# v's projection moves from the main tiles into the spectral stage of a hybrid encoder layer

## The edit

The values of all tiles are projected in the spectral stage. There the order of the products is turned round: x is scaled by the norm to bf16 (`dve_xb`), TensorE transposes it, v (`pe_V`) and the folded projection (`pe_proj`) are made from the same transposed tile, and the row DFT (`pe_G`) comes last, as one matmul on the evicted projection. v goes to DRAM (`vd`) and is loaded back by tile in the main stage (`sp_vr`). The transposes of the first four main tiles, and those of FT and abT of the first tile, are made by TensorE. The merge-gate weights of all six halves are loaded at pairs 5, 13, ... 45 of the spectral stage; before, three of them were issued at pairs 62, 65 and 66 and three after the stage.

```diff
-GM_OFF = 2432
-OFF = dict(gf=0, q=384, k=768, v=1152, gna=1536, qca=1920, gca=2176)
+GM_OFF = 2048
+OFF = dict(gf=0, q=384, k=768, gna=1152, qca=1536, gca=1792)
...
+    vd = nc.dram_tensor("vd", [16384, 384], BF16).ap()
...
+        Wv = at('Wv', o_M + 81856, [128, 8, 384], BF16)
+        WVS = at('wvs', o_L, [128, 8, 384], F32)
...
         def pe_T(pe, u):
-            v = u // 2
-            pe.wait_ge(a_cb, v + 1)
-            pe.wait_ge(a_f1, u + 1)
-            W(pe, a_ht, 2 * u - 2)
-            for h in range(2):
-                for c in range(4):
-                    mm = pe.matmul(bk[2 * (u % 2) + h][:, c * 128:(c + 1) * 128], lhsT=XB[v % 2][:, u % 2, (4 * h + c) * 128:(4 * h + c + 1) * 128], rhs=F1S[u % 4], start=True, stop=True)
-                mm.then_inc(a_T, 1)
+            pe.wait_ge(a_cb, u + 1)
+            W(pe, a_ht, u - 1)
+            for k in range(8):
+                mm = pe.transpose(out=bkT[u % 2][:, k, :], in_=XB[u % 3][:, k * 128:(k + 1) * 128], identity=ident)
+            mm.then_inc(a_T, 1)
+
+        def pe_V(pe, u):
+            a = NPJ[u]
+            pe.wait_ge(a_ht, u + 1)
+            if a == 0:
+                pe.wait_ge(s_wv, 8)
+                pe.wait_ge(p_we, 16)
+            W(pe, a_ve, a)
+            for k in range(8):
+                mm = pe.matmul(bk[4][:, 0:384], lhsT=HS[u % 2][:, k, :], rhs=Wv[:, k, :], start=(k == 0), stop=(k == 7))
+            mm.then_inc(a_v, 1)
         def pe_proj(pe, u):
             a = NPJ[u]
-            pe.wait_ge(a_ht, 2 * u + 2)
-            W(pe, a_d, a - 1)
-            if a == 0:
-                pe.wait_ge(p_we, 16)
+            W(pe, a_u, a - 1)
             for k in range(8):
-                mm = pe.matmul(bk[4 + a % 2][:, 0:392], lhsT=HS[u % 2][:, k, :], rhs=Wp[:, k, :], start=(k == 0), stop=(k == 7))
+                mm = pe.matmul(bk[2 + a % 2][:, 0:392], lhsT=HS[u % 2][:, k, :], rhs=Wp[:, k, :], start=(k == 0), stop=(k == 7))
             mm.then_inc(a_pj, 1)
...
+        def pe_G(pe, u):
+            a = NPJ[u]
+            pe.wait_ge(a_u, a + 1)
+            W(pe, a_d, a)
+            pe.wait_ge(s_f1, 32)
+            pe.matmul(bk[5][:, 0:392], lhsT=F1['p' if u < 64 else 's'], rhs=US[a % 2], start=True, stop=True).then_inc(a_g, 1)
...
+        def pe_Tp(pe, f):
+            pe.wait_ge(m_xn, f + 1)
+            if f < 2:
+                pe.wait_ge(a_ht, NTILE - 1 + f)
+            else:
+                pe.wait_ge(m_hp[f % 2], 1)
+            for k in range(8):
+                mm = pe.transpose(out=bkT[f % 2][:, k, :], in_=XQ[f][:, k * 128:(k + 1) * 128], identity=ident)
+            mm.then_inc(m_tp, 1)
...
                     pe_T(pe, u + 1)
+                else:
+                    pe_Tp(pe, 0)
+                if not IS_MEM[u]:
+                    pe_V(pe, u)
+                if u >= 1 and not IS_MEM[u - 1]:
+                    pe_G(pe, u - 1)
+                if u == NTILE - 1:
+                    pe_Tp(pe, 1)
...
+            pe_Tp(pe, 2)
+            pe_G(pe, NTILE - 1)
+            pe_Tp(pe, 3)
...
+        def act_v(act, u):
+            a = NPJ[u]
+            w = a // 2
+            act.wait_ge(a_v, a + 1)
+            W(act, s_vs[w % 4], 16 * (w // 4))
+            act.activation(out=VS[w % 4][:, a % 2, :], in_=bk[4][:, 0:384], func=AF.Copy).then_inc(a_ve, 1)
+
+        def v_store(act, w):
+            act.wait_ge(a_ve, 2 * w + 2)
+            c0 = 2 * (w % 32)
+            act.dma_start(out=vd_c['ps'[w // 32]][:, c0:c0 + 2, :], in_=VS[w % 4]).then_inc(s_vs[w % 4], 16)
...
-            act.wait_ge(a_pj, a + 1)
+            act.wait_ge(a_g, a + 1)
             W(act, s_gs[w % 3], 16 * (w // 3))
-            act.activation(out=GS[w % 3][:, a % 2, :], in_=bk[4 + a % 2][:, 0:392], func=AF.Copy).then_inc(a_d, 1)
+            act.activation(out=GS[w % 3][:, a % 2, :], in_=bk[5][:, 0:392], func=AF.Copy).then_inc(a_d, 1)
...
+            act.dma_start(out=WVS, in_=w_in[:, 1536:1920].rearrange("(k p) n -> p k n", p=128)).then_inc(s_wvs, 16)
...
+                if u >= 1 and not IS_MEM[u - 1] and u % 2 == 0:
+                    v_store(act, NPJ[u - 1] // 2)
+                if u >= 2 and not IS_MEM[u - 2] and u % 2:
+                    g_store(act, NPJ[u - 2] // 2)
...
-        def dve_cast(dve, v):
-            dve.wait_ge(s_x[v % 4], 16 * (v // 4 + 1))
-            W(dve, a_T, 4 * v - 4)
-            dve.tensor_copy(out=XB[v % 2], in_=X2[v % 4]).then_inc(a_cb, 1)
-
-        def dve_f1(dve, u):
+        def dve_xb(dve, u):
             v = u // 2
             dve.wait_ge(a_rs, v + 1)
-            W(dve, a_T, 2 * u - 6)
-            dve.tensor_scalar(out=F1S[u % 4], in0=F1[TAB(u)], scalar1=SA[v % 4][:, u % 2:u % 2 + 1], scalar2=None, op0=ALU.mult).then_inc(a_f1, 1)
+            W(dve, a_T, u - 2)
+            dve.tensor_scalar(out=XB[u % 3], in0=X2[v % 4][:, u % 2, :], scalar1=SA[v % 4][:, u % 2:u % 2 + 1], scalar2=None, op0=ALU.mult).then_inc(a_cb, 1)
         def dve_H(dve, u):
-            W(dve, a_pj, NPJ[u - 1] if u >= 1 else 0)
-            for h in range(2):
-                dve.wait_ge(a_T, 2 * u + h + 1)
-                src = bk[2 * (u % 2) + h].rearrange("p (k t) -> p k t", k=4)
-                if IS_MEM[u]:
-                    mi = (u - 64) // 2
-                    if mi == 2:
-                        dve.wait_ge(k_pe, 4)
-                    dve.tensor_tensor(out=MT[mi % 2][:, 4 * h:4 * h + 4, (u % 2) * 128:(u % 2) * 128 + 128], in0=src, in1=gmm_t[:, 4 * h:4 * h + 4].unsqueeze(2).broadcast_to([128, 4, 128]), op=ALU.mult).then_inc(a_ht, 1)
-                else:
-                    dve.tensor_copy(out=HS[u % 2][:, 4 * h:4 * h + 4, :], in_=src).then_inc(a_ht, 1)
+            dve.wait_ge(a_T, u + 1)
+            if IS_MEM[u]:
+                mi = (u - 64) // 2
+                if mi == 2:
+                    dve.wait_ge(k_pe, 4)
+                dve.tensor_tensor(out=MT[mi % 2][:, :, (u % 2) * 128:(u % 2) * 128 + 128], in0=bkT[u % 2], in1=gmm_t.unsqueeze(2).broadcast_to([128, 8, 128]), op=ALU.mult).then_inc(a_ht, 1)
+            else:
+                W(dve, a_pj, NPJ[u - 1] if u >= 1 else 0)
+                dve.tensor_copy(out=HS[u % 2], in_=bkT[u % 2]).then_inc(a_ht, 1)
+
+        def dve_u(dve, u):
+            a = NPJ[u]
+            dve.wait_ge(a_pj, a + 1)
+            W(dve, a_g, a - 1)
+            dve.tensor_copy(out=US[a % 2], in_=bk[2 + a % 2][:, 0:392]).then_inc(a_u, 1)
+
+        def dve_hp(dve, f):
+            dve.wait_ge(m_tp, f + 1)
+            dve.tensor_copy(out=HT[f], in_=bkT[f % 2]).then_inc(m_hp[f % 2], 1)
...
-                pool.dma_start(out=Win[k][:, 0:GM_OFF], in_=w_in[k * 128:(k + 1) * 128, 384:384 + GM_OFF]).then_inc(s_win, 16)
+                pool.dma_start(out=Win[k][:, 0:1152], in_=w_in[k * 128:(k + 1) * 128, 384:1536]).then_inc(s_win, 16)
+                pool.dma_start(out=Win[k][:, 1152:GM_OFF], in_=w_in[k * 128:(k + 1) * 128, 1920:2816]).then_inc(s_win, 16)
...
-            if v == 62:
-                pool_gate_weights(pool, 0)
-            if v == 64:
+            if v % 8 == 5 and v < 53:
+                pool_gate_weights(pool, v // 8)
+            if v == 66:
                 pool.dma_start(out=Wf, in_=w_f.rearrange("(k p) n -> p k n", p=128)).then_inc(s_wb[0], 16)
-            if v == 65:
-                pool_gate_weights(pool, 1)
-            if v == 66:
-                pool_gate_weights(pool, 2)
...
-            pool.wait_ge(m_hp[2], 16)
-            pool.wait_ge(m_hp[3], 16)
-            pool.dma_start(out=Wn, in_=w_n.rearrange("(k p) n -> p k n", p=128)).then_inc(s_wb[1], 16)
-            pool_gate_weights(pool, 3)
-            pool_gate_weights(pool, 4)
-            pool.wait_ge(m_hp[0], 16)
-            pool.wait_ge(m_hp[1], 16)
-            pool.dma_start(out=Wc, in_=w_c.rearrange("(k p) n -> p k n", p=128)).then_inc(s_wb[2], 16)
...
-            for k, name in (('p', 'f1_p'), ('s', 'f1_s'), ('m', 'ident')):
-                sp.dma_start(out=F1[k], in_=cst[name][:, :]).then_inc(s_f1, 16)
+            for i in range(2):
+                sp.wait_ge(s_wf1[i], 16)
+            sp.wait_ge(s_wvs, 16)
...
-                pe.wait_ge(m_ft, 16 * (i + 1))
+                if i == 0:
+                    pe.wait_ge(m_ft0, 1)
+                W(pe, m_ft, 16 * i)
                 a_, w_, nkc = FT, Wf, 3
             else:
-                pe.wait_ge(m_abt, 16 * (i + 1))
+                if i == 0:
+                    pe.wait_ge(m_ab0, 1)
+                W(pe, m_abt, 16 * i)
...
-                pe_branch(pe, i, 2)
+                if i == 0:
+                    pe.wait_ge(m_abn, 1)
+                    pe.wait_ge(m_abc, 1)
+                    for kc in range(5):
+                        mm = pe.transpose(out=bkt[BX][:, kc * 128:(kc + 1) * 128], in_=AB[:, kc * 128:(kc + 1) * 128], identity=ident)
+                    mm.then_inc(m_p0, 1)
+                else:
+                    pe_branch(pe, i, 2)
...
                     pe.wait_ge(m_e, e_b(n, 'n0'))
```

(161 more changed lines are left out.)

29 lines of the change are left out of this document (15 added, 14 removed).

## The program it belongs to

```python
h = rmsnorm(x, g_norm)
z = h @ w_in                                       # 1024 -> 5888
u_f, gate_f, qkv_na, gate_na, q_ca, gate_ca, g_merge = split(z)   # 384, 384, 1152, 384, 256, 256, 3072
y_f  = (Re(FFT2(u_f over positions, 96 channels of each group)) * silu(gate_f)) @ w_f_out
y_na = (neighbourhood_attention(q, k, v, rpb) * silu(gate_na)) @ w_na_out    # 6 heads x 64
y_ca = (cross_attention(q_ca, 256 memory tokens) * silu(gate_ca)) @ w_ca_out # 4 heads x 64
merged = sigmoid(gm0) * y_f + sigmoid(gm1) * y_na + sigmoid(gm2) * y_ca
out = rmsnorm(x + merged @ w_out, g_final)
```

## Where the time went without the edit

| | |
|---|---|
| median of 3 runs | 4145.51 us (4133.93 to 4452.38) |
| the profiled execution: its time, its span | 4136.42 us, 4134.7 us |
| PE, DVE, ACT busy | 3943.6 us (95%), 2542.5 us (61%), 1877.0 us (45%) |
| chain that ended last | PE 87%, DMA 7%, DVE 2% |
| chain, at 429.07 us | 17.87 us DMA hT<-xq |
| chain, at 467.94 us | 11.57 us DMA FT<-fb |
| chain, at 483.18 us | 13.40 us DMA abT<-ab |
| x<-xp, x<-xs loads | 32 and 32, 1024 KB each, 11.1 and 15.4 us to landing |

### One profiled run, no edit

The page is one execution under the profiler, slowest core; times in us unless marked ns, Lnnn a source line. Parts: engine busy times, 40 slices in busy tenths (PEclk is TensorE's granted clock), DMA queues, the critical chain, the costliest instruction groups (busy, mean ns, idle before and its releaser), DMA issues.

```text
span 4134.7 us, 102920 instructions; the slowest of 8 cores (4116.6 to 4134.7 us)
## 1 busy us (share of the span) xinstructions
PE 3943.6 (95%) x34880; PEld 2330.3 (56%) x34880; DVE 2542.5 (61%) x4641; ACT 1877.0 (45%) x3796; POOL 343.6 (8%) x596
## 2 busy tenths in 40 slices
PE   6776699999999999999999999999999999999998
PEld 4443455555555555555555555555555555555554
DVE  6766356666666666666656666656666666666664
ACT  5545244444444444444444444444444444444442
POOL 2212300000000000000000000000000000000000
PEclk9988899999999999999999999999999999999999
DMA  8999944443443444434434334334334334334332
GB/s 237 282 274 300 161 104 100 94 107 88 109 98 89 107 95 102 104 91 106 91 82 97 89 83 96 85 85 94 84 88 94 84 91 92 82 93 91 80 83 60
DMA packets 571511, 462.58 MB, mean 112 GB/s; under 512 B 461504, under 2 KB 504704, under 8 KB 562432
## 3 DMA queue, kind: packets, MB, share of 16 engines
q1 hardware_dynamic: 525952, 352.02, 37.7%
q0 software_dynamic: 31088, 84.70, 7.3%
q10 hardware_dynamic: 13968, 19.27, 1.3%
HBM read 279.19 MB, written 93.59 MB: 90 GB/s over the span
## 4 chain that ended last, share of the span: by engine, by line
PE 87%; DMA 7%; DVE 2%; issue 2%; ACT 1%; POOL 1%; SPq 1%; DVEq 0%; ACTq 0%; POOLq 0%
PE ps L781 46%; PE ps L787 11%; PE ps L812 10%; PE ps L840 10%; PE ps L956 3%; PE ps L822 3%; DMA gc<-gd_p 2%; DMA gd_p<-gs 2%; PE ps L387 1%; DMA abT<-ab 1%; PE ps L862 1%; PE ps L835 1%; DMA Wf<-w_in 1%; PE ps L432 1%; ACT junk L511 0%
## 5 line engine op out<-in xcount | busy, mean ns | idle before, releaser
L781 PE MATMUL ps<-Win,hT 128*128 128x512 bf16 (+2 forms) x10240 | 2089.4, 353 | 5.8 <-DVE xl L1149 4.5
L781 PEld LDWEIGHTS ps<-Win,hT 128*128 128x128 bf16 x10240 | 953.2, 98 | 845.2 <-issue 36.5
L1074 DVE SCALAR_TENSOR_TENSOR tr<-tr,ps 128x512 f32<-128x512 f32 x512 | 352.0, 687 | 684.4 <-PE ps L812 524.0
L787 PE MATMUL ps<-hT,Win 128*128 128x128 bf16 x8192 | 502.6, 220 | 7.7 <-DMA hT<-xq 7.3
L787 PEld LDWEIGHTS ps<-hT,Win 128*128 128x128 bf16 x8192 | 473.2, 98 | 39.4 <-issue 9.3
L840 PE MATMUL ps<-Wo,mT 128*128 128x512 bf16 x2048 | 487.2, 381 | 6.8 <-DMA mT<-mrg 5.8
L977 ACT ACTIVATE tr<-ps 128x512 f32<-128x512 f32 x512 | 306.9, 599 | 142.6 <-PE ps L781 122.6
L977 ACT ACTIVATE ta<-ps 128x512 f32<-128x512 f32 x256 | 153.2, 599 | 444.1 <-PE ps L781 444.1
L840 PEld LDWEIGHTS ps<-Wo,mT 128*128 128x128 bf16 x2048 | 200.8, 98 | 251.3 <-issue 11.5
L1019 ACT ACTIVATE Pn<-ps 128x512 bf16<-128x512 f32 x512 | 260.0, 588 | 8.3 <-PE ps L822 8.3
L1074 DVE SCALAR_TENSOR_TENSOR ta<-ta,ps 128x512 f32<-128x512 f32 x256 | 174.7, 682 | 129.8 <-ACT ta L977 121.5
(11 more groups left out here) (114 smaller groups left out, 4558.9 us busy)
## 6 DMA issues: line engine op xcount, KB each, us to landing
x<-xp SPq DMA_DIRECT2D x32, 1024.0 KB, 11.1
x<-xs SPq DMA_DIRECT2D x32, 1024.0 KB, 15.4
xl<-xp SPq DMA_DIRECT2D x64, 512.0 KB, 3.9
yp<-xl POOLq DMA_DIRECT2D x64, 512.0 KB, 3.5
xe<-xs SPq DMA_DIRECT2D x64, 512.0 KB, 4.2
xl<-xs SPq DMA_DIRECT2D x64, 512.0 KB, 3.9
ys<-xl POOLq DMA_DIRECT2D x64, 512.0 KB, 3.3
xe<-xp SPq DMA_DIRECT2D x60, 512.0 KB, 4.2
```

What stands on the lines that cost most here:

```text
L781: mm = pe.matmul(bk[bank][:, 0:n_], lhsT=h[:, k, :], rhs=Win[k][:, col:col + n_], start=(k == 0), stop=(k == 7))
L787: mm = pe.matmul(bk[bank][:, ch * 128:(ch + 1) * 128], lhsT=Win[k][:, col + ch * 128:col + (ch + 1) * 128], rhs=h[:, k, :], start=(k == 0) ...
L1074: dve.scalar_tensor_tensor(out=dst, in0=dst, scalar=1.0, in1=bk[BY], op0=ALU.add, op1=ALU.mult).then_inc(m_m, 1)
```

## Expected

The prediction took DMA to bound the spectral stage, with PE nearly limiting too, and PE to be busy 3607 of 3634 us in the main stage before. Sum: 4135 - 15 + 72 - 40 = 4152 us; predicted 4150, range 4075 to 4225.

## Measured

Change in run time: +2.0%.

The changed kernel takes 1.0199 times the time of the kernel before, with a 95% interval of 1.016 to 1.0238: some 80 us more. The interval reaches across 2%, so it stays open whether the loss is more than that. The profiled execution took 4219.34 us beside 4136.42 us, with a span of 4217.8 us beside 4134.7 us. (The plain median of its four executions, 4265.06 us, holds two that were disturbed on one die; the ratio leaves such executions out, before and after.)

The account below looks back on a forecast made before the run.

Parts of the forecast that it names:

- the likeliest case: Whole kernel: predicted 4150 us beside 4135 us, no real change; within 2% given a chance of 0.76.
- v's 166 us in the main stage: Main stage: v's 1.30 us a tile leaves PE, but gf waits 1.15 to 1.2 us; 15 us left.
- The spectral stage ends about 72 us later: Spectral stage: added DMA work, 35 us for storing v, 33 for gate weights, about 4 for v's weights.
- nearly limits too: Spectral stage: PE grows to 7600 columns a tile, 3.2 us at full clock, so it nearly limits beside DMA.
- The seam between the stages gives back 40 us: Seam: DMA waits of 17.9, 11.6 and 13.4 us largely go, and prologue v products, less v's first loads: 40 us.
- The gate weights cost the stage 33 us: Spectral stage: five sets of gate weights that came later before add 33 us of DMA work.
- Strongest way to slower: Spectral stage: PE at clock 0.88, 3.9 us a tile, end near 560, kernel 4235 us; over 2% slower, chance 0.13.

## Review

### Why the prediction was right about the main stage and short on the spectral stage

The forecast was 4150 us, no real change, with 4075 to 4225 as its range, where the kernel before spans 4135 us. The measured ratio is 1.0199 (1.016 to 1.0238) and the profiled execution 4219.34 us. That is inside the range by less than 6 us, and some 70 us slower than the likeliest case. Three terms missed in the same direction, and the width of the range, not the working, took them up: that it still held is in part luck.

**The main cause.** The change takes the eight matmuls of v (the values' projection), 1.30 us of PE, out of each of 128 main tiles, and the main stage gets no shorter. v stood between the output product and gf, the projection of the Fourier branch's gate. Both of these write the same PSUM bank, BX, and gf may overwrite it only when DVE has added the residual to what the output product left there. v's time covered that add. With v gone, PE waits for it: 145.6 us in 126 tiles, where it had waited 4.5 us. Meanwhile v's work and traffic make the first, spectral stage longer: the first residual add of the main stage comes 74.7 us later.

Two experiments show the first half of this. With seven of v's eight matmuls taken out of the kernel before and nothing else changed, the time stays (ratio 1.0002, interval 0.9971 to 1.0034) and the wait rises to 125.4 us. With gf put in the score bank that v used to fill, the changed kernel takes 0.9801 (0.9773 to 0.983) of the kernel before, and the main stage is 160.1 us shorter.

Point by point:

- *v's 166 us in the main stage are almost all lost to gf's wait for the residual add: right.* The step said 0.12 us a tile would be left, 15 us. It left out most of the hand-over from DVE to PE, 0.14 us, which takes that as well: from the output product to gf it is 3.02 us now and was 3.03 us. The main stage came out 8.4 us longer, with 9.9 us of waits for abT's transposes where there had been 3.0 us. A miss of 23 us.
- *The spectral stage ends about 72 us later, as a sum of DMA work (35 us for v's stores, 33 for gate weights, 4 for v's weights): too small, and for the first half the wrong engine.* The stage ended 100.1 us later, a miss of 28 us. The step set PE's new 3.2 us a tile beside the stage's mean of 3.1 us, wrote that PE "nearly limits too", and gave this no price. But the stage is two halves. In the first, the prompt's, the stores of the result had spread over 151.9 us, 2.45 us a tile, and now spread over 200.2 us, 3.23 us a tile, with PE busy 100.00 of 100 us at a granted clock of 1.00. Two runs show that PE sets this pace: neither v's stores cut to 2 of 128 partitions nor gate weights loaded late again moved the 200.2 us. The DMA engines are close behind: with v's product cut to an eighth their busy share is 1.05 and the stores still spread over 192.4 us; only the product cut and the store cut together bring 172.0 us. The second half grew by 53.5 us. There the chain that ended last goes in turn through loads for the column DFTs and the attention's table (107.2 us, before 103.5) and through PE's matmuls (127 us, before 42). Up to the first residual add the product cut wins 22.7 us, the store cut 13.5 us, and both 58.7 us. How the 53.5 us divide between PE and DMA was not taken apart further.
- *The seam between the stages gives back 40 us, as the DMA waits for transposes and the prologue's v products go: too large, and the reason is only in part borne out.* It gave back 25.4 us (72.3 us instead of 97.7). With the gate weights loaded late again the seam is 95.4 us, only 2.3 us below the kernel before, although the transposes and v's products are gone from it there too. So in this order of work the gain depends on the early gate weights. Of the three DMA waits of 17.87, 11.57 and 13.40 us the transposes' parts went, but others came out from behind them. The chain of the changed kernel has, in the seam (start us, us):

```profile
537.85 4.54 DMA gd_s<-gs
544.49 18.15 DMA ybuf<-ym
```

  and PE's timeline there shows its longest idle time:

```profile
563.43 0.48 PE L1045 MATMUL ps<-ident,fb 128*128 128x128 bf16 x3 [4.44 <-DVE fb L1261]
```

  The first gated Fourier tile now waits for y to come back from DRAM. A miss of 15 us.
- *The gate weights cost the stage 33 us: too large.* With them loaded late again, the stage ended only 11.0 us earlier, all of it in the second half, and the first residual add came 12.1 us later. The price of 33 us counted as if DMA alone held the stage.
- *Strongest way to slower, PE at clock 0.88 in the whole stage and 3.9 us a tile, the stage's end near 560 us, 4235 us in all: it did not come by the clock.* The clock was 1.00 in the first half and 0.90 to 0.97 in most of the second. It had been 1.00 from 100 to 200 us before the change as well; the 0.88 was read from 300 to 400 us alone. The 4235 us also do not follow from the prediction's own terms: a stage 130 us longer gives 4135 + 130 - 15 - 40 = 4210 us. Yet the stage's end, 537.3 us, came nearer to this case than to the likeliest one (some 509 us).

The three misses all point the same way, 23 + 28 + 15 = 66 us: the 17 us forecast beside the measured 83.1 us of the two spans.

The Trainium skill, page "Perfetto Trace Analysis", section "Matmuls", says that independent groups of matmuls should rotate through different PSUM banks, so that the eviction of one overlaps the next group. The runs here agree, with a number: with gf in a score bank instead of BX, the main stage is 160.1 us shorter, 1.27 us for each of the 126 tiles that waited. The page "TensorE: Matmul & The Clock Gate" of the Trainium skill, section "Step-by-step: what each phase is for", states that a matmul streams one column a cycle; the trace agrees, with 10240 columns in 4.32 us (24 matmuls of one main tile of the kernel before) at a granted clock of 1.00, the 2.4 GHz level: 0.42 ns a column.

### What to carry to other kernels

Before a product is taken away from the engine that is 99% busy, ask what it covers: if the next one writes the bank that the last one filled, the product was the cover for the reader in between, and the gain is lost until one of the two gets another bank. Cutting the product to an eighth in the old kernel tests this before any of the move is built, and here it would have said zero. And where work is moved into a stage that already has one full engine, take the stage apart first. Its mean of 3.1 us a tile hid a half that ran at 2.45 us, and there the moved work made PE, at 3.23 us a tile, the limit. Then relieve each engine alone and both together: where two limits are this close (with PE relieved, still 3.10 us), neither cut alone shows what the work costs.

### What the runs showed of the hardware

- PE takes 0.14 us from the end of DVE's read of a bank to its first matmul into it (2018.68 to 2018.82 us; 0.14 to 0.15 us in four tiles near 1000 and 3000 us). At 128 tiles this is as large as the whole gain that was forecast for the main stage.
- An idle of 1.1 to 1.3 us in each tile of 28 us did not lower the granted clock: 1.00 in the main stage, with and without the wait.
- In the spectral stage the granted clock was 1.00 where PE was never idle, but the busy share does not settle it. In windows of 100 us it was 0.90 with PE at 81 us, 0.88 at 66 us before the change, and yet 1.00 at 75 us (100 to 200 us, before the change) and 0.95 at 74 us (the same window, v's product cut to an eighth).
